# Block C of a two-block transformer kernel, with its recurrent heads and its latent attention placed between halves of wide products

**Profile.** One profiled execution on the slowest core, in us unless ns is written; L12 is line 12 of the kernel. 1 busy time (PEld: TensorE's weight loads), 2 busy tenths in 40 slices (PEclk: granted clock), 3 DMA queues, 4 the chain that ended last, 5 costly groups with the idle time before them and its releaser, 6 DMA issues.

```text
span 2456.2 us, 24619 instructions
## 1 busy us (share of the span) xinstructions
PE 2231.9 (91%) x10387; PEld 1853.5 (75%) x10387; DVE 1449.5 (59%) x1353; ACT 990.9 (40%) x981; POOL 35.7 (1%) x47
## 2 busy tenths in 40 slices
...
GB/s 291 284 241 281 231 75 341 156 255 189 290 292 227 29 186 297 189 259 217 281 322 179 144 0 69 1 171 240 203 208 188 241 204 190 259 186 194 261 180 134
DMA packets 73403, 502.86 MB, mean 205 GB/s; under 512 B 8720, under 2 KB 9168, under 8 KB 15952
## 3 DMA queue, kind: packets, MB, share of 16 engines
...
q10 hardware_dynamic: 288, 0.10, 0.0%
...
## 4 chain that ended last, share of the span: by engine, by line
PE 83%; DVE 9%; ACT 4%; issue 2%; DMA 1%; SPq 1%; POOL 0%; DVEq 0%; ACTq 0%; POOLq 0%
PE products L1899 75%; PE transposed L1943 2%; DVE w_low L1242 1%; ACT w_high L784 1%; PE aside L2134 1%; DVE h_weights_t L1742 1%; DMA raw<-in_w_b_out 1%; PE transposed L2292 1%; PE transposed L1986 1%; SPq L618 0%; ACT h_decay L1112 0%; PE products L2255 0%; DMA raw<-in_w_a_idx 0%; DVE h_keys_queries L1733 0%; DVE residual L1500 0%
## 5 line engine op out<-in xcount | busy, mean ns | idle before, releaser
L1242 DVE TENSOR_TENSOR w_low<-raw,w_high 128x2048 fp32r<-128x2048 f32 (+3 forms) x360 | 800.5, 2225 | 777.3 <-ACT w_high L784 776.7
L784 ACT ACTIVATE w_high<-raw 128x2048 fp32r<-128x2048 f32 (+3 forms) x360 | 669.1, 1859 | 1101.9 <-PE products L1899 1029.7
L1899 PE MATMUL products<-w_high,x_high 128*128 128x512 f32 (+3 forms) x2352 | 918.0, 390 | 35.8 <-DVE w_low L1242 29.4
L1899 PE MATMUL products<-w_low,x_high 128*128 128x512 f32 (+3 forms) x2352 | 908.4, 386 | 0.0
L1899 PE MATMUL products<-w_high,x_low 128*128 128x512 f32 (+3 forms) x2352 | 907.9, 386 | 0.0
L1899 PEld LDWEIGHTS products<-w_high,x_high 128*128 128x128 f32 x2352 | 449.6, 191 | 122.4 <-issue 32.2
L1899 PEld LDWEIGHTS products<-w_high,x_low 128*128 128x128 f32 x2352 | 448.6, 191 | 85.6
L1899 PEld LDWEIGHTS products<-w_low,x_high 128*128 128x128 f32 x2352 | 449.6, 191 | 83.7 <-issue 1.4
L1256 DVE SCALAR_TENSOR_TENSOR raw<-raw,cond_row 128x2048 f32<-128x2048 f32 x96 | 219.3, 2285 | 0.0
L1899 PE MATMUL products<-w_high,u_high 128*128 128x512 f32 x512 | 200.0, 391 | 0.0
L1899 PE MATMUL products<-w_high,u_low 128*128 128x512 f32 x512 | 199.3, 389 | 0.0
...
## 6 DMA issues: line engine op xcount, KB each, us to landing
raw<-in_w_mlp SPq DMA_DIRECT2D x128, 1024.0 KB, 4.9
...
```

The costliest lines, as they stand in the source:

```text
L784: act.activation(m.hi[:, slot(st, u, j), 0:n], m.raw[:, at % 4, 0:n], ACT.Copy).then_inc(m.s_w_high, 1)
L1242: dve.tensor_tensor(m.lo[:, r, 0:n], m.raw[:, at % 4, 0:n], m.hi[:, r, 0:n].bitcast(F32), ALU.subtract).then_inc(m.s_raw_used, 1)
L1899: ins = pe.matmul(bank, x[:, x0 + kk, a], wt[(slice(None),) + w], start=first and kk == 0 and n == 0, stop=last and kk == st.kq - 1 and n ...
```

**Old kernel.**

| | us |
|---|---|
| median of 3 runs (2455.19 to 2461.97) | 2456.04 |
| profiled execution | 2458.01 |
| its span | 2456.2 |
| PE busy | 2231.9 (91%) |
| DVE busy | 1449.5 (59%) |
| ACT busy | 990.9 (40%) |
| POOL busy | 35.7 (1%) |

**Reference program.**

```
mod = silu(c) @ w_mod + b_mod                     # six rows of 2048
h = rmsnorm(x, pre_mix_g) * (1 + scale_a) + shift_a
q_lat, kv_lat, k_rope, hq, f_fwd, f_bwd, hi, hg = split(h @ w_in)   # 512 256 64, then 5 x 1024
# latent attention, 8 heads
q  = rmsnorm(q_lat, q_norm_g) @ w_uq              # 8 x (128 + 64 with rope)
kv = rmsnorm(kv_lat, kv_norm_g) @ w_ukv           # 8 x (128 keys + 128 values)
attn = softmax((q_nope k_nope' + q_rope k_rope') * scale) v
# HGRN2, 8 heads, forward and backward scan, f = lb + (1 - lb) * sigmoid(f_logit)
S_t = diag(f_t) S_(t-1) + (1 - f_t) hi_t';  o_t = S_t' hq_t
rec = rmsnorm(o_fwd + o_bwd, hgrn_norm_g) * silu(hg)
x = x + gate_a * rmsnorm(concat(attn, rec) @ w_out, post_mix_g)
h = rmsnorm(x, pre_mlp_g) * (1 + scale_m) + shift_m
x = x + gate_m * rmsnorm(relu(h @ w_up)^2 @ w_down, post_mlp_g)
```

**Patch.** The order of block C becomes: c_f, c_hq, then c_hi, c_mla and c_hg by row-block halves, then uq, ukv, c_oh and c_om.

- `half` is the 12 matmuls of one quarter for one row block. Between the 48 halves of c_hi, c_mla and c_hg stand the 48 steps of the HGRN heads (`heads_slot`, six steps a head, one head after the other); parts of a head reach into the next head's steps, those of the last into uq. The latents' norm is done beside steps 35 to 41.
- w_out is split by its rows: c_oh takes the half that multiplies HGRN's output, and between its halves and the first of c_om stand the slots of the latent attention (`mla_slot`), one head at a time; c_om takes the latent half, and DVE adds it to what ACT has kept of c_oh.
- The w_mod tiles that stood beside c_hi, c_hg move to earlier units, three in a unit (table LEAD).
- c_hi, c_mla, c_hg, uq and ukv use three of the four raw slots; the fourth holds the latents.
- The queries are multiplied into the decays' place, so that `block_products` reads its moving operand through `crossed`; the keys go where the conditioning row (`cond_row`) was, which is brought and put through SiLU again later.
- The level masks are bytes instead of int32. The queries of latent attention lie padded, without a copy on POOL.
- `x_row_scale` and the reload of `cond_row` stand on ACT between the two units of c_om.

PE's program inside one HGRN head, before: `spans` go to the banks `products` and `aside`, the block products to `transposed`; all belong to heads, with the waits on ACT's decays (h_ex), DVE's products (h_mul) and DVE's choice by masks (h_msk).

The diff, cut to its core:

```
-    ("b_kvq", 6, (0, 2, 2, 2, 2, 2), 4, 512), ("b_gate", 4, (2, 2, 2, 2), 4, 512), ("b_out", 4, (0, 2, 2, 2), 4, 512),
+    ("b_kvq", 6, (0, 3, 3, 3, 2, 2), 4, 512), ("b_gate", 4, (2, 2, 2, 2), 4, 512), ("b_out", 4, (0, 2, 2, 2), 4, 512),
     ("ple1", 4, (0, 2, 2, 2), 4, 512),
-    ("c_hq", 2, (0, 2), 4, 512), ("c_f", 4, (2, 2, 2, 2), 4, 512), ("c_hi", 2, (2, 2), 4, 512), ("c_hg", 2, (2, 2), 4, 512),
-    ("c_mla", 2, (0, 0), 4, 416), ("uq", 1, (0,), 4, 384), ("ukv", 1, (0,), 2, 512),
-    ("c_out", 4, (0, 0, 0, 0), 4, 512), ("mlp", 32, (0, 2, 2, 0, 0, 0, 0, 0) * 4, 4, 512),
+    ("c_f", 4, (0, 3, 3, 3), 4, 512), ("c_hq", 2, (3, 3), 4, 512), ("c_hi", 2, (0, 0), 4, 512), ("c_mla", 2, (0, 0), 4, 416),
+    ("c_hg", 2, (0, 0), 4, 512), ("uq", 1, (0,), 4, 384), ("ukv", 1, (0,), 2, 512),
+    ("c_oh", 2, (0, 0), 4, 512), ("c_om", 2, (0, 0), 4, 512), ("mlp", 32, (0, 2, 2, 0, 0, 0, 0, 0) * 4, 4, 512),
 ]
-FROM_SLOT_0 = ("a_out", "b_out", "c_out")
+FROM_SLOT_0 = ("a_out", "b_out")
+THREE_RAW = ("c_hi", "c_mla", "c_hg", "uq", "ukv")
+BY_ROWS = ("c_hi", "c_mla", "c_hg")
+HALVES = {"c_oh": (2, 3), "c_om": (0, 1)}
+LEAD = {0: (0, 0, 0, 0, 0), 2: (0, 0, 1, 1, 2), 3: (0, 0, 1, 2, 3)}
...
-    masks = np.ascontiguousarray(np.stack(masks, axis=1).reshape(P, -1), dtype=np.int32)
+    masks = np.ascontiguousarray(np.stack(masks, axis=1).reshape(P, -1), dtype=np.uint8)
...
+    sp.wait_ge(m.s_m_pmt, 3)
+    unit_by_unit("c_oh")
+    sp.wait_ge(m.s_h_am, 2 * HH)
+    bring(m.cond[:], rows(d.c, D), m.s_cond_landed)
+    unit_by_unit("c_om")
     def x_rows():
-        for b in range(2):
-            sp.wait_ge(m.s_t_free[b], 21 - b)
+        sp.wait_ge(m.s_m_done, MH + 2)
...
-    def scale_plus_one(st, i, k):
-        if 2 * i + k == 3:
-            act.wait_ge(m.s_gain_rows_landed, 64)
-            act.activation(m.x_sc[:], m.x_sc[:], ACT.Identity, bias=1.0).then_inc(m.s_x_scale, 1)
-    gemm("c_out", scale_plus_one, late=4)
...
+    high(om, 0, [3])
+    act.wait_ge(m.s_cond_landed, 32)
+    act.activation(m.cond[:], m.cond[:], ACT.Silu).then_inc(m.s_cond_ready, 1)
+    act.wait_ge(m.s_gain_rows_landed, 64)
+    act.activation(m.x_sc[:], m.x_sc[:], ACT.Identity, bias=1.0).then_inc(m.s_x_scale, 1)
+    high(om, 1)
...
+    low(ukv, 0, [0])
+    dve.wait_ge(m.s_h_sq, RB * HH)
+    dve.tensor_scalar(m.h_ms[:], m.h_ms[:], 1.0 / HD, RMS_EPS, ALU.mult, ALU.add).then_inc(m.s_h_ms1, 1)
+    low(ukv, 0, [1])
+    dve.wait_ge(m.s_h_std, 1)
...
+    def block_products(group, levels, banks):
+        for blk in range(RB):
+            for n, l in enumerate(levels):
+                queries = crossed(m.h_e[:, group, :, l, P * blk:P * blk + P], P >> (4 * group + l), True)
+                ins = pe.matmul(banks[:, blk, P * n:P * n + P], m.h_kd[:, group, l, P * blk:P * blk + P], queries, start=True, stop=True)
+        return ins
...
+        if h < HH and s == 5:
+            pe.wait_ge(m.s_h_mul, 2 * h + 1)
+            if p >= 0:
+                pe.wait_ge(m.s_h_red, p + 1)
+            block_products(0, range(1, 4), y_banks)
+            for blk in range(RB):
+                other = slice(P * (1 - blk), P * (1 - blk) + P)
+                own = slice(P * blk, P * blk + P)
+                ins = pe.matmul(m.t[:, blk, 3 * P:4 * P], m.h_kd[:, 0, 0, own], m.h_e[:, 0, blk, 0, other], start=True, stop=True)
...
+    def half(st, u, j, bank, rb, x0, first, last):
+        for kk in range(st.kq):
+            w = (slot(st, u, j), slice(st.width * kk, st.width * kk + st.width))
+            for n, (x, wt) in enumerate(((m.xh, m.hi), (m.xh, m.lo), (m.xl, m.hi))):
+                ins = pe.matmul(bank[:, 0:st.width], x[:, x0 + kk, P * rb:P * rb + P], wt[(slice(None),) + w],
+                                start=first and kk == 0 and n == 0, stop=last and kk == st.kq - 1 and n == 2)
+        return ins
+    def by_rows(name, first, slots):
         st = PLAN[name]
+        for u in range(st.units):
+            for j in range(4):
+                pe.wait_ge(m.s_raw_used, quarter_at(st, u, j) + 5)
+                for rb in range(RB):
+                    if j == 0 and first + u:
+                        pe.wait_ge(m.s_r_free[rb], first + u)
+                    ins = half(st, u, j, m.g[:, rb], rb, 4 * j, j == 0, j == 3)
+                    if rb:
+                        ins.then_inc(m.s_w_used, 1)
+                    elif j == 3:
+                        ins.then_inc(m.s_r_done, 1)
+                    slots(8 * (first + u) + 2 * j + rb)
+    by_rows("c_hi", 0, heads_slot)
+    by_rows("c_mla", 2, heads_slot)
+    by_rows("c_hg", 4, heads_slot)
...
+    for b in range(8):
+        u, j = divmod(b, 4)
+        k = (b // 2) % 2
+        if b % 2 == 0:
+            pe.wait_ge(m.s_g_free[k], (oh.s0 + b // 2) // 2 + 1)
+        pe.wait_ge(m.s_raw_used, quarter_at(oh, u, j) + 5)
         for rb in range(RB):
+            ins = half(oh, u, j, m.g[:, 2 * k + rb], rb, 8 + 4 * (b % 2), b % 2 == 0, b % 2 == 1)
+            if rb:
+                ins.then_inc(m.s_w_used, 1)
+            mla_slot(2 * b + rb)
...
+    rest = list(range(16, MLA_FIRST_SLOT + 2 * MH + 4))
+    for b in range(8):
+        u, j = divmod(b, 4)
+        k = j % 2
+        if j < 2:
+            pe.wait_ge(m.s_g_free[k], (om.s0 + 2 * u + k) // 2 + 1)
+        if b == 2:
+            for n in rest:
+                mla_slot(n)
+            pe.wait_ge(m.s_m_done, MH + 2)
+        elif b == 0:
+            pe.wait_ge(m.s_m_done, 4 + 2)
+        pe.wait_ge(m.s_raw_used, quarter_at(om, u, j) + 5)
+        for rb in range(RB):
+            ins = half(om, u, j, m.g[:, 2 * k + rb], rb, 4 * (j // 2), j < 2, j >= 2)
+            if rb:
+                ins.then_inc(m.s_w_used, 1)
+            if b < 2:
+                mla_slot(rest.pop(0))
```

More of the change, by code:

```diff
@@ L105, with raw_plan @@
 PLAN = plan()
+def raw_plan():
+    at, slots, counts, before = 0, [], [], []
+    last, n = [-1] * 4, [0] * 4
+    for st in PLAN.values():
+        places = range(3 if st.name in THREE_RAW else 4)
+        for _ in range(4 * st.units + sum(st.mods)):
+            k = min(places, key=lambda i: last[i])
+            n[k] += 1
+            slots.append(k)
+            counts.append(n[k])
+            before.append(last[k])
+            last[k] = at
+            at += 1
+    return slots, counts, before, sorted((last[k], k) for k in range(4))
+RAW_SLOT, RAW_COUNT, RAW_BEFORE, RAW_LAST = raw_plan()
 def quarter_at(st, u, j):
-    return st.q0[u] + j + (j // 2 if st.mods[u] else 0)
+    return st.q0[u] + j + LEAD[st.mods[u]][j]
 def slot(st, u, j):
@@ L1057, in scalar_program, with log_f, queries @@
+    gemm("c_f", forget, late=1)
+    high_unit("c_hq", 0, [3])
+    def log_f(u):
+        act.wait_ge(m.s_h_fr, u + 1)
+        act.activation(m.h_lf[:, :, 512 * u:512 * u + 512], m.pf[:, :, 512 * u:512 * u + 512], ACT.Ln).then_inc(m.s_h_logf, 1)
+    def queries(st, i, k):
+        keep(m.pq, 0)(st, i, k)
+        if k == 0:
+            for u in range(3):
+                log_f(u)
+        else:
+            log_f(3)
+    gemm("c_hq", queries, late=1)
     mod_store(2, MODS_FIRST, MODS_MIXER)
@@ new lines, in ahead_of, with ahead, with_norm @@
+    def ahead_of(name):
+        st = PLAN[name]
+        def ahead(u, j):
+            if j == 0:
+                high_unit(name, u, [3])
+            elif u + 1 < st.units:
+                high_unit(name, u + 1, [j - 1])
+            else:
+                high_unit(st.next, 0, [j - 1])
+        return ahead
+    log_f_high(0)
+    by_rows("c_hi", 0, m.pv, ACT.Copy, 0, heads_slot, ahead_of("c_hi"))
+    def with_norm(n):
+        heads_slot(n)
+        if n == MLA_STD_SLOT:
+            std(4, 2 * RB)
@@ new lines, in decayed @@
+    def decayed(h, group):
+        dve.wait_ge(m.s_h_ex, 4 * h + 2 * group + 2)
+        for l in range(4):
+            half = P >> (4 * group + l)
+            e = m.h_e[:, group, :, l]
+            keys, queries = (x.rearrange("p (b s h) -> p b s h", s=2, h=half) for x in (m.h_kd[:, group, l], m.h_qt[:]))
+            lane.did(dve.tensor_tensor(keys, crossed(m.h_kt[:], half), crossed(e, half), ALU.mult))
+            ins = dve.tensor_tensor(crossed(e, half, True), queries, crossed(e, half, True), ALU.mult)
+            if l < 3:
+                lane.did(ins)
+        ins.then_inc(m.s_h_mul, 1)
@@ new lines, in vector_program @@
+    log_f_low(0)
+    by_rows = [("c_hi", u, j) for u in range(2) for j in range(4)] + [("c_mla", u, j) for u in range(2) for j in range(4)]
+    by_rows += [("c_hg", u, j) for u in range(2) for j in range(4)]
+    following = by_rows[3:] + [("uq", 0, j) for j in range(3)]
+    for b in range(24):
+        heads_slot(2 * b)
+        mla_norm(2 * b)
+        if b:
+            name, u, j = following[b - 1]
+            low_unit(name, u, [j])
+        heads_slot(2 * b + 1)
+        mla_norm(2 * b + 1)
```

963 lines of the change are left out of this document (515 added, 448 removed).

**Predicted.** PE was taken to bound the kernel, with engines waiting for one another in block C. PE's work of 478.9 us plus 50.2 of waits gave 529.1 against 572.0, so 2413.1, plus 2 for the unseen: 2415, range 2397 to 2440.

**Outcome.** Change in run time: -1.7%.

The changed kernel takes 2417.34 us (median; 2416.42 to 2418.13), the kernel before 2458.58 in the four runs beside it: a ratio of 0.9832, with a 95% interval from 0.9815 to 0.9849. The forecast was 2415, with a range of 2397 to 2440. The profiled execution of the changed kernel took 2416.42, its span is 2414.6, where 2458.01 and 2456.2 stood before: 41.6 us less.

The account below looks back on a forecast made before the run.

Parts of the forecast that it names:

- (c): From the latents to w_uq: PE waits for copies and w_high on ACT, then DVE's x_low; 3.4 us.
- (e): Columns and rope before w_out: 2.4 us for column copies, 6.6 for DVE's rope and next w_low; 9.0 in (f)'s sum.
- (h): w_out's latent half: PE waits 16.9 us behind the late residual rows and x_row_scale, plus one restart of 1.85.
- (b): Six head steps between 48 halves: gaps should go, PE bounds the section; 3.2 us for about 32 extra starts.
- (d): HGRN's norm ahead of w_ukv: PE waits 1.1 and 5.2 us for ACT and DVE, together 6.3.
- (f): Low clock: wide products run slowly after the waits of (c), (d) and (e); 1.85 us each, 5.5 together.
- Three tiles a unit: Three w_mod tiles a unit instead of two: DMA load taken as hidden, 0 us; at 302 GB/s 20 us more.
- The crossed operand: Heads' block products reading queries in strips: from next to nothing to 23 us on PE; lower end taken.
- (1): Rival, better: half of the 37 us in (c), (d), (e), (h) doesn't show; about 2397; chance 0.15.
- (2): Rival: HGRN heads keep 2 to 3 us of gaps each, 2431 to 2439, or DMA limits, 2435; chance 0.16.
- (4): Rival: halves run dense but latent attention beside w_out starves, one head in flight; 2447, no change; chance 0.04.
- (3): Rival, slower: crossed operand costs PE at every level; all lost at 0.38 us more a pair, 2491 at 4 times; chance 0.08.

Follow-up runs that it names:

- the last run: Changed kernel with row's operation last, w_low and rope before HGRN's norm, POOL's gates product later, HGRN's output columns copied before w_out's third w_high, w_out's first w_low earlier: 2382.59 us.
- the run with DVE's order alone: Changed kernel with all w_low of w_ukv and the queries' rope made on DVE before HGRN's norm: 2409.45 us, ratio 0.9811 to the kernel before.
- the run with POOL later: Changed kernel with POOL's two products of rows waiting for DVE's w_low of w_out's last but one quarter: 2410.19 us in one run.

**Why the prediction was right, and where two errors met.**

The time was right, and the mechanism: PE's work stays, the waits between engines go, new ones come at the places named. But 2415 against 2417 flatters the sum. For the stretch it had 529.1 us and 537.9 were measured, 8.8 too few, of which (c), (e) and (h) are 8.6; and before the stretch 7.5 us went that no step had. That the two nearly cancel is luck.

- *PE's work, and (b).* For the halves and heads the sum had 205.2 us, 3.2 of starts and 1.8 of transposes behind them; less 2.7 of the last head that lie in w_uq, 207.5. From the first half to the wait before w_uq 208.3 were measured. Right, and shown by doubling w_low. The starts are there: the first product behind a head's step at 1266.35 has a pitch of 0.31 us, where 0.23 follows. Within it are small waits that the sum lacked and a little room that covered them: PE was busy for 205.1 us, and waited for 0.96 once, for 0.15 twice, and for 1.91 at the latents' norm, where ACT's copy of weights stands behind a w_high and table loads.
- *(a), (d), (g).* Right to 0.3 us.
- *(c).* The 1.3 us lacking are POOL's: a product of 2.39 us over DVE's h_keys. Without it the wait is 3.17, for 3.4.
- *(e).* 11.4 for 9.0. I left out ACT's own queue, as its timeline in the changed kernel shows: the copies of the columns (x_high) stand behind two w_high of w_out, of which the first waits for w_ukv's products.

```profile
1492.41 1.92 ACT L816 ACTIVATE w_high<-raw 128x2048 fp32r<-128x2048 f32 x1 [7.49 <-PE products L2035]
...
1495.15 1.91 ACT L816 ACTIVATE w_high<-raw 128x2048 fp32r<-128x2048 f32 x1
...
1497.87 1.07 ACT L881 ACTIVATE x_high<-transposed 128x512 fp32r<-128x512 f32 x2
```

  This order was changed only together with others, in the last run: the three waits there are 5.5 us, where the run with DVE's order alone has 7.1. So ACT's share is read from the rows and not shown by itself.

- *(f).* Right: 5.6 us for 5.5. Behind the waits the granted clock is 0.50, as in this window behind (d), and 1.00 a few products later.

```profile
1487.32:1491.30 3.98, 3.98 (x9) 3.12 (x10) 0.99 (x1) 0.00 (x0) 0.00 (x0) 0.50 0.80 266
```

  Nine products start 0.43 us apart there, where 0.228 follows: 1.9 us. Nine of w_uq (0.32 for 0.174) make 1.45, six before w_out 1.3, and eight transposes in (e) 0.9.
- *(h).* The step that was mis-sized: 16.9 against 21.8. Its chain was right, and not by errors that cancel, as the run with POOL later shows: there the rows land 19.5 us behind the attention's end (19.3 in the prediction), the bank is free at 29.0 (28.9), and PE has 12.1 of work (12.0). The term that failed is the two w_low, 9.39 us for 4.45: POOL's two products, which start when the rows land, cost the rest. The restart behind it is 1.8 for 1.85. The prediction priced the x_row_scale operation and not what its end and the rows' landing set off on another engine.
- *Three tiles a unit.* Right: the units with three were dense, 121.02 of 121.03 us in c_f and c_hq, at 314 GB/s and a share of 0.83.
- *The crossed operand.* The lower end was taken, and the truth was a little above it, 1.7 to 2 us. DVE's rows were the wrong witness for PE.
- *The 7.5 us ahead.* The diff moves the loads of spans, masks and gain behind the first stage. That was read as housekeeping and not priced; moving them back costs 5.2, and 5.4 of the 7.5 are there at the end of the first long link (87.08 before, 81.71 in the changed kernel). The remaining 2 us are not settled: in ten kernels with the same program up to there, c_f's long link starts anywhere from 1115.16 to 1121.10, so they are within what one execution differs from the next.

The rivals: (1), half of the waits hidden, was wrong, the waits came as lined up; the handshakes of (2) and the starving of (4) did not come; in (3) the cost exists, 2 us at most of the 43 from which it would decide.
